# Last stage of a decoder step: the final norm with one prompt token per partition instead of one feature per partition

## The chip, the cores and the metric

The kernel runs on all 8 cores of one Trainium2 chip, one program on each, with no exchange between them. The time is the device time of the slowest core in microseconds (us). A core has TensorE (matmuls, its weight loads shown apart as PEld), VectorE (DVE), ScalarE (ACT), GpSimd (POOL) and SyncE (SP), which here issues nearly all transfers. Engines run their own instruction lists in order and meet at semaphores.

## The reference

One step of a decoder layer for two request groups with the same weights: a prompt of 1024 tokens and 8 samples of 8 new tokens. A mixer of four gated branches, cross attention over 256 memory tokens and a squared-ReLU MLP each add to x; then comes a last RMSNorm. Only the end matters here:

```
def rmsnorm(x, g):
    y = x * rsqrt(mean(x * x, axis=-1) + EPS)
    return y * g

x = x + square(relu(rmsnorm(x, norm_ffn_g) @ w1)) @ w2     # 1024 -> 4096 -> 1024
return rmsnorm(x, norm_f_g), ...                            # y_prompt, y_sample
```

Everything is float32.

## The kernel before

Each core takes 128 prompt tokens and one sample of 8 decode tokens: T = 136 columns. Activations lie feature-major: 1024 features are KT = 8 tiles of 128 partitions, tokens are the columns. A unit is one output tile of 128 features: 8 matmuls (32 in "f2") that accumulate into one of six PSUM banks, `bank(unit)`. Two further banks are AUX0 and AUX1. Every float32 matmul appears in the trace as two instructions. `is_done(unit)` is TensorE's semaphore that a unit is summed, `is_out(unit)` that another engine has read it out of its bank.

The order of the work is written out by hand, engine by engine, and each engine's block is a straight list. The stages are: branch projections, branch gates and projections ("p"), memory keys and values ("k", "v"), "mix", "q", attention ("ss", "st", "sv", "o"), "xo", "f1" (32 units) and "f2" (8 units of 32 matmuls, lines 725 to 738). SP streams the weights in pairs of panels of 1024 KB into a ring of six buffers and six more (`extra`) that reuse memory of finished stages. Every load waits until the units that used the buffer before are done.

In f2, VectorE adds each finished unit to x2 (`residual`, L1122, result x3, which shares its memory with the first input and so reads x_in in the trace) and multiplies the tile by the gain of the last norm (`gain`, L1128, result h). ScalarE squares x3 (L854) and POOL adds up the squares over the tiles (L1287). For the last tile TensorE itself adds x2 by an identity matmul (L735) ahead of that unit's weights, so that ScalarE (L900) and VectorE (L1196) can read the sum straight from PSUM. Then a matmul with a matrix of ones sums the squares over the partitions (L633, L635) so that every partition holds each token's sum, ScalarE takes the root of 136 columns (L758), VectorE the reciprocal (L1199), and three multiplications scale h (L1203). SP stores parts 0 and 2 of y (L431), ScalarE part 1 (L903). The host turns y back to token-major.

Turns (transposes by TensorE, one instruction each, the tile as weights and the identity as moving data) occur in the attention stage, at lines 666, 674 and 692.

Of the kernel before, what the change touches and what calls it, by code (L numbers as in the profile page):

```python
# [65 lines left out]
KEY_SLOTS = 3  # L66
WARM_UP = 10
FIRST = 6
Y_TILES = (0, 3, 6, 8)
# [89 lines left out]
def build_program():  # L159
# [14 lines left out]
    y_d = dram_out("y", [P, KT, T])  # L174
# [83 lines left out]
    att = merged  # L258
    inv_ms = mrstd[:, 0:T]
    x3 = x[:, :, 0:T]  # L260

    def col(name, i=0):
        return cols[:, COLS[name] + i:COLS[name] + i + 1]
# [24 lines left out]
    x1_part, x2_part, x3_part = sem("x1_part"), sem("x2_part"), sem("x3_part")  # L288
    gained = sem("gained")
# [17 lines left out]
    x3_sq, x3_sum, x3_std, y_ready = (sem(n) for n in ("x3_sq", "x3_sum", "x3_std", "y_ready"))  # L307
    y_rstd = sem("y_rstd")
# [48 lines left out]

    def y_part(j):

        return slice(Y_TILES[j], Y_TILES[j + 1])  # L360

    AUX0, AUX1 = PS[:, BANKS, :], PS[:, BANKS + 1, :]

    with ctx, nc.Block() as block:

        @block.sync
        def _(sp):
            def home_is_free(i):

                if BEFORE[i] is not None:  # L370
                    for j in range(2):
                        sp.wait_ge(*has_left(2 * BEFORE[i] + j))
# [12 lines left out]
                if HOME_OF[i] >= HOME_MEM:  # L385
                    sp.wait_ge(*is_done(("v", KT - 1)))

            def pair(i):
                home_is_free(i)
                sp.dma_start(home(i), weights_d[i - FIRST // 2]).then_inc(home_in[HOME_OF[i]], 16)  # L390

            half = KT // 2

            def first(s, j):

                dst = home(j // 2).rearrange("p (b s c) -> p b s c", b=2, s=2)[:, j % 2, s, :]
                sp.dma_start(dst, first_d[s, j]).then_inc(first_in[s][j], 16)  # L397

            sp.dma_start(x[:, 0:half, :], x_d[0]).then_inc(x_in, 16)
            for j in range(FIRST):  # L400
                first(0, j)
            sp.dma_start(x[:, half:, :], x_d[1]).then_inc(x_in2, 16)
            for j in range(FIRST):
                first(1, j)
            for i in range(FIRST // 2, N_PAIRS):
                pair(i)
                if i == 4:
                    sp.dma_start(cols[:, KT:], cols_d[:, KT:]).then_inc(cols_in, 16)
# [20 lines left out]
            for j in (0, 2):  # L429
                sp.wait_ge(y_ready, j + 1)  # L430
                sp.dma_start(y_d[:, y_part(j), :], h[:, y_part(j), 0:T]).then_inc(outs, 16)  # L431
            sp.wait_ge(outs, 16 * 5)

        @block.tensor
        def _(pe):
# [189 lines left out]
                unit("mix", m, lambda k: merged[:, k, :], T)  # L625


            def mean_squares(out, part, sq_sem=None):

                pe.wait_ge(part, 1)  # L630
                if sq_sem is None:
                    return column_sums(out[:, 0:T], squares[:, 0, 0:T])
                mm(out[:, 0:T], ones[:, :], squares[:, 0, 0:T], start=True, stop=False)  # L633
                pe.wait_ge(sq_sem, KT)
                return mm(out[:, 0:T], ones[:, :], squares[:, KT - 1, 0:T], start=False, stop=True)  # L635

            values_part(0, 0)
            mean_squares(AUX0, x1_part).then_inc(x1_sum, 1)
# [82 lines left out]
            for n in range(FT):  # L721
                unit("f1", n, gained_x2 if n == 0 else lambda k: x3[:, k, :], T)
                if n == 0:
                    mean_squares(AUX0, x2_part).then_inc(x2_sum, 1)
            for m in range(KT):
                free(("f2", m))
                for j in range(4):
                    w = panel("f2", 4 * m + j)
                    for k in range(KT):
                        n = KT * j + k  # L730
                        if m == 0:
                            pe.wait_ge(hid_scaled, n + 1)
# [3 lines left out]
                        ins = mm(bank(("f2", m))[:, 0:T], w[:, k, :], hidden[:, n, :],  # L736
                                 start=n == 0 and m < KT - 1, stop=n == FT - 1)
                ins.then_inc(unit_done, 1)
            mean_squares(AUX1, x3_part, x3_sq).then_inc(x3_sum, 1)

        @block.scalar
        def _(act):
# [154 lines left out]
            for m in range(KT - 1):  # L897
                square(("f2", m), x3, m, x3_sq)
            act.wait_ge(*is_done(("f2", KT - 1)))
            f(squares[:, KT - 1, 0:T], bank(("f2", KT - 1))[:, 0:T], ACT.Square).then_inc(x3_sq, 1)  # L900
            root(rstd[:, 0:T], AUX1[:, 0:T], D_MODEL, x3_sum, x3_std)
            act.wait_ge(y_ready, 2)
            act.dma_start(y_d[:, y_part(1), :], h[:, y_part(1), 0:T]).then_inc(outs, 16)  # L903

        @block.vector
        def _(dve):
# [281 lines left out]
            for n in range(FT):  # L1188
                tile = hidden[:, n, :]
                dve.wait_ge(*is_out(("f1", n)))  # L1190
                v.tensor_tensor(tile, tile, tile, ALU.mult).then_inc(hidden_ready, 1)  # L1191
            for m in range(KT - 1):
                residual(("f2", m), x3, x2, m)
                gain(h, x3, m, "norm_f_g", ("f2", m))
            dve.wait_ge(x3_sq, KT)
            v.tensor_scalar(h[:, KT - 1, 0:T], bank(("f2", KT - 1))[:, 0:T], col("norm_f_g", KT - 1), None,  # L1196
                            ALU.mult).then_inc(gained, 1)
            dve.wait_ge(x3_std, 1)
            v.reciprocal(rstd[:, 0:T], rstd[:, 0:T]).then_inc(y_rstd, 1)  # L1199
            dve.wait_ge(y_rstd, 1)  # L1200
            dve.wait_ge(gained, 3 * KT)
            for j in range(3):
                v.tensor_tensor(h[:, y_part(j), 0:T], h[:, y_part(j), 0:T],  # L1203
                                over_tiles(rstd[:, 0:T], Y_TILES[j + 1] - Y_TILES[j]), ALU.mult).then_inc(y_ready, 1)

        @block.gpsimd
        def _(pool):
# [89 lines left out]
            add_squares(x3_sq, KT - 1, x3_part)  # L1297

    return nc

# [112 lines left out]
```

## Time and profile before

| | us |
|---|---|
| median of 3 runs | 419.54 |
| lowest and highest run | 396.92, 419.98 |
| the profiled execution | 396.9 |
| its span (slowest core, core 5) | 395.4 |
| spans of all cores | 391.8 to 395.4 |
| TensorE busy | 385.0 (97%) |
| VectorE, ScalarE, POOL busy | 152.5, 89.9, 64.6 |

The span goes from the first to the last instruction of a core. TensorE is busy nearly throughout; matmuls are pipelined, so the busy time of overlapping instructions isn't the sum of their lengths. The granted clock of TensorE reads 0.9 or more of full speed in every fortieth of the span but the second and the last, which read 0.8. The weight loads end about 40 us before the span does.

### The profile page before, as it was taken

Reading aid. Unit: us, or ns where it says so; the run is one execution under the profiler, and the core shown is the slowest. Engines: PE = TensorE matmul, PEld = TensorE weight load, DVE = VectorE, ACT = ScalarE, POOL = GpSimd, SP = SyncE. Lnnn points to the kernel's source line nnn. Section 1 sums busy time; section 2 is a strip of 40 time slices with the busy share of each in tenths; the row PEclk is TensorE's granted clock in tenths of the full one; section 3 lists DMA queues with packets and bytes.
Section 4 is the critical chain, followed back from the end, with each engine's and each line's share of the span. In section 5 each row is a group of like instructions: output and inputs, shape, how many; then the busy total and the mean of one; then the engine's idle time right before and its main releaser. Section 6 shows DMA issues by size and latency. Waiting matters only on the chain.

```text
span 395.4 us, 8582 instructions; the slowest of 8 cores (391.8 to 395.4 us)
## 1 busy us (share of the span) xinstructions
PE 385.0 (97%) x3101; PEld 375.5 (95%) x3101; DVE 152.5 (39%) x362; ACT 89.9 (23%) x209; POOL 64.6 (16%) x136
## 2 busy tenths in 40 slices
PE   7899999999999999999999999999999999999993
PEld 7799999999999988999999988999999999999993
DVE  2253798628926475333423256123111110100102
ACT  2021103334334483003011452311111112000000
POOL 0003785002000000132420000022222221000000
PEclk9899999999999999999999999999999999999998
DMA  7999999999999299699997989079999999850001
GB/s 191 299 318 325 331 333 329 320 340 334 340 340 322 72 307 326 234 279 288 259 307 260 288 264 348 39 219 269 322 327 338 344 338 351 284 204 2 1 2 56
DMA packets 17288, 103.28 MB, mean 261 GB/s; under 512 B 1984, under 2 KB 3392, under 8 KB 5472
## 3 DMA queue, kind: packets, MB, share of 16 engines
q1 hardware_dynamic: 16704, 102.53, 79.8%
q8 instruction: 26, 0.43, 0.4%
q10 hardware_dynamic: 544, 0.21, 0.2%
q14 instruction: 14, 0.11, 0.1%
HBM read 101.70 MB, written 1.03 MB: 260 GB/s over the span
## 4 chain that ended last, share of the span: by engine, by line
PE 94%; DMA 3%; SPq 1%; DVE 0%; issue 0%; ACT 0%; DVEq 0%; ACTq 0%
PE ps L456 53%; PE ps L736 15%; PE ps L609 8%; PE ps L585 4%; PE ps L569 4%; DMA ring<-first 3%; PE ps L483 2%; PE ps L570 2%; PE ps L586 2%; PE ps L621 1%; PE ps L701 1%; PE ps L651 1%; SPq L397 1%; PE ps L461 1%; PE ps L685 0%
## 5 line engine op out<-in xcount | busy, mean ns | idle before, releaser
L456 PE MATMUL ps<-h,ring 128*128 128x136 f32 (+2 forms) x640 | 76.8, 280 | 0.0
L456 PEld LDWEIGHTS ps<-h,ring 128*128 128x128 f32 x640 | 75.8, 189 | 0.2
L456 PE MATMUL ps<-h,extra 128*128 128x136 f32 (+1 forms) x384 | 45.6, 278 | 0.0
L456 PEld LDWEIGHTS ps<-h,extra 128*128 128x128 f32 x384 | 45.1, 189 | 0.0
L1003 DVE SCALAR_TENSOR_TENSOR conv<-d_ext,cols_s,conv 128x166 f32<-128x166 f32 x120 | 42.9, 430 | 0.0
L736 PE MATMUL ps<-big,ring 128*128 128x136 f32 x320 | 37.6, 279 | 0.0
L736 PEld LDWEIGHTS ps<-big,ring 128*128 128x128 f32 x320 | 37.3, 190 | 0.0
L456 PE MATMUL ps<-x_in,extra 128*128 128x136 f32 x256 | 30.1, 278 | 0.0
L456 PE MATMUL ps<-x_in,ring 128*128 128x136 f32 x256 | 30.0, 278 | 0.0
L456 PEld LDWEIGHTS ps<-x_in,extra 128*128 128x128 f32 x256 | 29.9, 189 | 0.0
L609 PE MATMUL ps<-branch,ring 128*128 128x136 f32 x256 | 29.8, 279 | 0.0
L456 PEld LDWEIGHTS ps<-x_in,ring 128*128 128x128 f32 x256 | 29.8, 189 | 0.0
L609 PEld LDWEIGHTS ps<-branch,ring 128*128 128x128 f32 x256 | 29.7, 190 | 0.1
L1287 POOL TENSOR_TENSOR squares<-squares 128x136 f32<-128x136 f32 x20 | 8.9, 445 | 120.6 <-ACT squares L854 120.6
L1191 DVE TENSOR_TENSOR big<-big 128x136 f32<-128x136 f32 x32 | 9.7, 303 | 47.0 <-ACT big L764 46.8
L456 PE MATMUL ps<-merged,ring 128*128 128x136 f32 x224 | 26.3, 279 | 0.0
L456 PEld LDWEIGHTS ps<-merged,ring 128*128 128x128 f32 x224 | 26.1, 190 | 0.0
L736 PE MATMUL ps<-big,extra 128*128 128x136 f32 x192 | 22.4, 279 | 0.0
L1296 POOL TENSOR_TENSOR big<-big,mrstd 128x136 f32<-128x136 f32 x32 | 15.1, 472 | 44.5 <-DVE big L1191 44.5
L736 PEld LDWEIGHTS ps<-big,extra 128*128 128x128 f32 x192 | 22.3, 190 | 0.0
L764 ACT ACTIVATE big<-ps 128x136 f32<-128x136 f32 x32 | 9.1, 284 | 50.0 <-PE ps L456 50.0
L1122 DVE TENSOR_TENSOR x_in<-ps,x 128x136 f32<-128x136 f32 x7 | 2.1, 300 | 47.0 <-PE ps L736 47.0
(196 smaller groups left out, 451.1 us busy)
## 6 DMA issues: line engine op xcount, KB each, us to landing
ring<-weights SPq DMA_DIRECT2D x63, 1024.0 KB, 11.2
extra<-weights SPq DMA_DIRECT2D x26, 1024.0 KB, 16.3
ring<-first SPq DMA_DIRECT2D x12, 256.0 KB, 9.0
big<-mem SPq DMA_DIRECT2D x1, 1024.0 KB, 25.2
k_cache_s<-k_cache SPq DMA_DIRECT2D x1, 1024.0 KB, 9.7
v_cache_s<-v_cache SPq DMA_DIRECT2D x1, 1024.0 KB, 12.4
x_in<-x SPq DMA_DIRECT2D x2, 332.0 KB, 6.6
mats_s<-mats SPq DMA_DIRECT2D x1, 608.0 KB, 26.3
```

What stands on the lines that cost most here:

```text
L456: ins = mm(bank((n, i))[:, 0:width], w[:, k, :], rhs(k), start=k == 0, stop=k == KT - 1)
L483: ins = mm(bank((n, c))[:, 0:TX], w[:, k, :], gx[:, k, :], start=k == 0, stop=k == KT - 1)
L569: mm(both, hi[:, k, :], mem_pair[:, :, k, :], start=k == 0, stop=False)
L570: ins = mm(out[:, 0:N_MEM], lo[:, k, :], mem_hi[:, k, :], start=False, stop=k == KT - 1)
L585: mm(both, mem_hi[:, k, rows], w[:, :, :, k, :], start=k == 0, stop=False)
L609: ins = mm(bank(("p", 2 * i + s))[:, 0:T], w[:, CT * s + c, :], branch[:, CT * b + c, :], start=c == 0, stop=c == CT - 1)
L736: ins = mm(bank(("f2", m))[:, 0:T], w[:, k, :], hidden[:, n, :], start=n == 0 and m < KT - 1, stop=n == FT - 1)
L764: f(dst, bank(unit)[:, 0:width], func, **kw).then_inc(out_sem(unit), 1)
L1003: ins = v.scalar_tensor_tensor(out=out, in0=seen, scalar=col("cconv_w", i * CT + c), in1=out, op0=ALU.mult, op1=ALU.add)
L1191: v.tensor_tensor(tile, tile, tile, ALU.mult).then_inc(hidden_ready, 1)
L1287: link(g_.tensor_tensor(squares[:, 0, 0:T], squares[:, 0, 0:T], squares[:, m, 0:T], ALU.add))
L1296: g_.tensor_tensor(hidden[:, n, :], hidden[:, n, :], inv_ms, ALU.mult).then_inc(hid_scaled, 1)
```

## The change

The prompt part of the last norm is worked out token-major. TensorE turns each x3 tile's 128 prompt columns into AUX0 and AUX1 (`last_turn`, L733 of the changed kernel), so that a partition holds one prompt token and its 1024 features lie along the columns. ScalarE squares 4, 3 and 1 turned tiles with a running sum along the columns (`token_squares`, three columns of `fin`), and takes one root per partition; VectorE multiplies the turned tiles by the gain (`token_gains`, from a gain that is loaded in 128 equal rows, 512 KB), takes one reciprocal per partition and scales. The last tile is scaled and multiplied by its gain in one instruction from PSUM. ScalarE scales and stores the first 448 columns of y, VectorE two parts of 224, SP stores two. The last tile's residual is added by VectorE as those of the other tiles; the identity matmul is gone.

The 8 decode tokens stay feature-major: their squares, a sum by ones (8 columns), root, reciprocal and one multiplication by POOL, and a store of their own of 32 KB. POOL no longer adds the squares of the last stage.

```
+            for j in (2, 1):                                            # SP
+                sp.wait_ge(y_ready, 3 - j)
+                sp.dma_start(y_d[:, y_part(j)], y[:, y_part(j)]).then_inc(outs, 16)
+            sp.wait_ge(ys_ready, 1)
+            sp.dma_start(ys_d, ys[:, :]).then_inc(outs, 16)
...
+            def last_turn(m):                                           # TensorE
+                pe.wait_ge(*is_out(("f2", m)))
+                turn(PS[:, BANKS + m // 4, (m % 4) * P:(m % 4 + 1) * P], x3[:, m, 0:TOK], ident).then_inc(x3_turned, 1)
...
-                        if m == KT - 1 and n == 0:
-                            mm(bank(("f2", m))[:, 0:T], ident, x2[:, m, :], start=True, stop=False)
+                        if m == KT - 1 and n == FT // 2:
+                            last_turn(KT - 2)
...
-            mean_squares(AUX1, x3_part, x3_sq).then_inc(x3_sum, 1)
+                if 0 < m < KT - 1:
+                    last_turn(m - 1)
+            pe.wait_ge(xs_part, 1)
+            mm(xs_mean, ones[:, :], part_sum[:, 0:DEC_L], start=True, stop=False)
+            last_turn(KT - 1)
+            pe.wait_ge(xs_sq, 2)
+            mm(xs_mean, ones[:, :], squares[:, KT - 1, TOK:T], start=False, stop=True).then_inc(xs_sum, 1)
...
+            def token_squares(turned, j, cols):                         # ScalarE
+                act.wait_ge(x3_turned, turned)
+                f(y_sq[:, cols], PS[:, BANKS:BANKS + 2, :].rearrange("p b t -> p (b t)")[:, cols], ACT.Square,
+                  accum_out=fin[:, j:j + 1]).then_inc(x3_sq, 1)
...
+            f(fin[:, 4:5], fin[:, 2:3], ACT.Sqrt, bias=fin[:, 3:4], scale=1.0 / D_MODEL).then_inc(x3_std, 1)
+            root(rstd[:, 0:DEC_L], xs_mean, D_MODEL, xs_sum, xs_std)
+            act.wait_ge(y_rstd, 1)
+            f(y[:, y_part(0)], y[:, y_part(0)], ACT.Copy, scale=fin[:, 5:6]).then_inc(y_left, 1)
+            act.wait_ge(y_left, 1)
+            act.dma_start(y_d[:, y_part(0)], y[:, y_part(0)]).then_inc(outs, 16)
```

SP's queue gets the gain's load behind the store of mem_v and ahead of the weight loads that follow:

```
                     sp.dma_start(v_d, vals[0:OWN_MEM, 0, :]).then_inc(v_stored, 16)
+                    sp.wait_ge(*is_done(("o", KT - 1)))
+                    sp.dma_start(gain_f, gain_d).then_inc(gain_in, 16)
```

TensorE's list at the end of f2, before (`big` is the MLP's hidden tile, `ring` the weights); the last unit ends in the row ahead of L633:

```order
L736 MATMUL ps<-big,ring 128x136 [waits home_in5]
L736 MATMUL ps<-big,ring 128x136 x7
L633 MATMUL ps<-squares,ones 128x136 [waits x3_part]
L635 MATMUL ps<-squares,ones 128x136 [waits x3_sq]
L364 UNCONDITIONAL_BRANCH
```

The same place in the changed kernel, from the middle of the last unit on (`mats_s` holds the identity, x_in is x3):

```order
L733 MATMUL ps<-mats_s,x_in 128x128 [waits home_in5,evacuated0]
L745 MATMUL ps<-big,ring 128x136 x8
L745 MATMUL ps<-big,ring 128x136 [waits home_in5]
L745 MATMUL ps<-big,ring 128x136 x7
L751 MATMUL ps<-part_sum,ones 128x8 [waits xs_part]
L733 MATMUL ps<-mats_s,x_in 128x128 [waits evacuated1]
L754 MATMUL ps<-squares,ones 128x8 [waits xs_sq]
```

A turn stands in the middle of the last unit, and behind it the turn of the last tile waits for VectorE's residual (evacuated1). The two column sums over 136 columns became two over 8.

VectorE's list from the last unit on, before:

```order
L1196 TENSOR_SCALAR h<-ps,cols_s 128x136 [waits x3_sq]
L1199 RECIPROCAL rstd<-rstd 128x136 [waits x3_std]
L1203 TENSOR_TENSOR h<-h,rstd 128x3x136 [waits y_rstd,gained]
L1203 TENSOR_TENSOR h<-h,rstd 128x3x136
L1203 TENSOR_TENSOR h<-h,rstd 128x2x136
```

And in the changed kernel, from the product of turned tiles 4 to 6 with the gain on (`wide` holds y and the gain):

```order
L1230 TENSOR_TENSOR wide<-ps,wide 128x384 [waits x3_sq]
L1242 TENSOR_TENSOR fin<-fin 128x1
L1243 TENSOR_SCALAR fin<-fin 128x1 [waits dve_step]
L1151 TENSOR_TENSOR x_in<-ps,x 128x136 [waits unit_done]
L1224 TENSOR_SCALAR h<-x_in,cols_s 128x8 [waits evacuated1]
L1247 RECIPROCAL fin<-fin 128x1 [waits x3_std]
L1250 SCALAR_TENSOR_TENSOR wide<-ps,fin,wide 128x128 [waits y_rstd]
L1253 RECIPROCAL rstd<-rstd 128x8 [waits xs_std]
L1256 TENSOR_SCALAR wide<-wide,fin 128x224 [waits gained]
L1256 TENSOR_SCALAR wide<-wide,fin 128x224
```

The residual of the last tile (L1151) is now VectorE's, behind the work on turned tiles 4 to 6; the reciprocal goes from 136 columns to one, and a second one of 8 columns for the decode tokens stands ahead of the two scalings.

## Rows read from the trace of the kernel before

**Rows 1.** The page's head: span, instructions, and the spans of the eight cores.
```profile
span 395.4 us, 8582 instructions; the slowest of 8 cores (391.8 to 395.4 us)
```
**Rows 2.** Spans and granted clocks: a core that shares the next latest end.
```profile
core 3: 392.8 us, clock 0.994
```
**Rows 3.** The chain of waits from 355 us on: start, length, engine and line.
```profile
380.57 0.23 PE ps L735 x2
380.80 7.43 PE ps L736 x64
...
388.31 0.29 ACT squares L900
...
388.74 0.48 PE ps L635 x2
...
389.31 0.38 ACT rstd L758
...
389.78 1.01 DVE rstd L1199
...
390.96 0.58 DVE h L1203
```
**Rows 4.** Line 431, SP's stores: ns least/median/most, first and last start; landing times.
```profile
L431 SPq DMA_DIRECT2D y<-h x2: 390/395/400, 391.6 to 392.5; - x2
...
DMA to landing us min/median/max: 2.2/2.4/2.6
```
**Rows 5.** Transfers of the span: count, KB each, median us from issue to landing.
```profile
y<-h ACTq DMA_DIRECT2D x1, 204.0 KB, 2.5
y<-h SPq DMA_DIRECT2D x1, 136.0 KB, 2.6
...
cols_s<-cols ACTq DMA_DIRECT2D x1, 4.0 KB, 4.3
```
**Rows 6.** TensorE in order of time, 243 to 244.3 us: start, length, line.
```profile
243.25 0.38 PE L674 MATMUL ps<-mats_s,probs_s 128*128 128x128 f32 x2
...
243.70 0.28 PE L586 MATMUL ps<-w_second,mem_pair 128*128 128x256 f32 x1
243.82 0.40 PE L585 MATMUL ps<-w_second,mem_pair 128*128 128x512 f32 x1
244.05 0.28 PE L586 MATMUL ps<-w_second,mem_pair 128*128 128x256 f32 x1
```
**Rows 7.** Busy time in f2: PE, PEld, DVE, ACT, POOL, clock, DMA, GB/s.
```profile
345.00:384.00 39.00, 39.00 (x340) 39.00 (x339) 2.96 (x10) 1.59 (x5) 2.27 (x5) 1.00 0.15 55
```
**Rows 8.** VectorE's groups by shape: busy us, mean ns, idle before.
```profile
L1122 DVE TENSOR_TENSOR x_in<-ps,x 128x136 f32<-128x136 f32 x7 | 2.1, 300 | 47.0 <-PE ps L736 47.0
...
L1161 DVE TENSOR_SCALAR wide<-wide,soft 128x256 f32<-128x256 f32 x4 | 1.1, 349 | 0.1
...
L1165 DVE RECIPROCAL soft<-soft 128x1 f32<-128x1 f32 x1 | 0.2, 157 | 0.0
```
**Rows 9.** ScalarE's groups by shape.
```profile
L764 ACT ACTIVATE merged<-ps 128x128 f32<-128x128 f32 x8 | 2.2, 278 | 1.4 <-PE ps L701 1.4
...
L896 ACT ACTIVATE soft<-eps 128x1 f32<-128x1 f32 x1 | 0.2, 203 | 0.0
```
**Rows 10.** SP's queue in order of time, 215 to 365 us.
```profile
270.24 8.72 SPq L390 DMA_DIRECT2D extra<-weights  x6
```
**Rows 11.** Transfers between 235 and 300 us, columns as in rows 5.
```profile
extra<-weights SPq DMA_DIRECT2D x6, 1024.0 KB, 12.4
```
**Rows 12.** TensorE in order of time, 268 to 281 us.
```profile
276.62 4.56 PE L456 MATMUL ps<-x_in,ring 128*128 128x136 f32 x38
```
**Rows 13.** ScalarE in order of time, 233.6 to 234.7 us: activations with running sums.
```profile
233.71 0.48 ACT L873 ACTIVATE wide<-ps,soft 128x256 f32<-128x256 f32 x1
234.07 0.21 ACT L873 ACTIVATION_READ_ACCUMULATOR wide<-ps,soft 128x1 f32 x1
```
**Rows 14.** The page's costliest groups: POOL's product in f1.
```profile
L1296 POOL TENSOR_TENSOR big<-big,mrstd 128x136 f32<-128x136 f32 x32 | 15.1, 472 | 44.5 <-DVE big L1191 44.5
```

More of the change, by code:

```diff
@@ L68 @@
 FIRST = 6
-Y_TILES = (0, 3, 6, 8)
+Y_COLS = (0, 448, 672, 1024)
 PANELS = [(n, c) for c in range(CT) for n in ("da", "db")]
@@ L173, in build_program @@
     kc_d, vc_d = dram_in("k_cache", [P, KT, N_MEM]), dram_in("v_cache", [P, MT, D_MODEL])
-    y_d = dram_out("y", [P, KT, T])
+    gain_d = dram_in("norm_f", [P, D_MODEL])
+    y_d, ys_d = dram_out("y", [P, D_MODEL]), dram_out("ys", [P, KT * DEC_L])
     states_d = dram_out("states", [P, STATES])
@@ L260, in build_program @@
     x3 = x[:, :, 0:T]
+    y, y_sq, gain_f = (wide[:, i * D_MODEL:(i + 1) * D_MODEL] for i in range(3))
+    fin, ys = sb("fin", [P, 6]), sb("ys_s", [P, KT * DEC_L])
     def col(name, i=0):
@@ L287, in build_program @@
     cv_part, cv_sq_part, d_part, d_sq_part = (sem(n) for n in ("cv_part", "cv_sq_part", "d_part", "d_sq_part"))
-    x1_part, x2_part, x3_part = sem("x1_part"), sem("x2_part"), sem("x3_part")
-    gained = sem("gained")
+    x1_part, x2_part, xs_part = sem("x1_part"), sem("x2_part"), sem("xs_part")
+    gained, gain_in = sem("gained"), sem("gain_in")
     v_stored, states_packed, keys_packed = sem("v_stored"), sem("states_packed"), sem("keys_packed")
@@ L306, in build_program @@
     hidden_ready = sem("hidden_ready")
-    x3_sq, x3_sum, x3_std, y_ready = (sem(n) for n in ("x3_sq", "x3_sum", "x3_std", "y_ready"))
-    y_rstd = sem("y_rstd")
+    x3_turned, x3_sq, x3_bias, x3_std, y_rstd, y_left, y_ready = (sem(n) for n in (
+        "x3_turned", "x3_sq", "x3_bias", "x3_std", "y_rstd", "y_left", "y_ready"))
+    xs_sq, xs_sum, xs_std, ys_rstd, ys_ready = (sem(n) for n in ("xs_sq", "xs_sum", "xs_std", "ys_rstd", "ys_ready"))
     dve_step, pool_step, act_step = sem("dve_step"), sem("pool_step"), sem("act_step")
@@ L358, in y_part @@
     def y_part(j):
-        return slice(Y_TILES[j], Y_TILES[j + 1])
+        return slice(Y_COLS[j], Y_COLS[j + 1])
+    xs_mean = bank(("f2", 2))[:, 0:DEC_L]
     AUX0, AUX1 = PS[:, BANKS, :], PS[:, BANKS + 1, :]
@@ L428, in _ @@
                     sp.dma_start(v_d, vals[0:OWN_MEM, 0, :]).then_inc(v_stored, 16)
[L429 to L432, printed above, removed]
+                    sp.wait_ge(*is_done(("o", KT - 1)))
[5 more added lines that the diff above has]
+            sp.dma_start(ys_d, ys[:, :]).then_inc(outs, 16)
+            sp.wait_ge(outs, 16 * 6)
         @block.tensor
@@ L625, in _, with mean_squares @@
                 unit("mix", m, lambda k: merged[:, k, :], T)
-            def mean_squares(out, part, sq_sem=None):
+            def mean_squares(out, part):
                 pe.wait_ge(part, 1)
[L631 to L635, printed above, removed]
+                return column_sums(out[:, 0:T], squares[:, 0, 0:T])
             values_part(0, 0)
@@ L732, in _ @@
                             pe.wait_ge(hid_scaled, n + 1)
-                        if m == KT - 1 and n == 0:
-                            mm(bank(("f2", m))[:, 0:T], ident, x2[:, m, :], start=True, stop=False)
+                        if m == KT - 1 and n == FT // 2:
+                            last_turn(KT - 2)
                         ins = mm(bank(("f2", m))[:, 0:T], w[:, k, :], hidden[:, n, :],
-                                 start=n == 0 and m < KT - 1, stop=n == FT - 1)
+                                 start=n == 0, stop=n == FT - 1)
                 ins.then_inc(unit_done, 1)
-            mean_squares(AUX1, x3_part, x3_sq).then_inc(x3_sum, 1)
+                if 0 < m < KT - 1:
[5 more added lines that the diff above has]
+            mm(xs_mean, ones[:, :], squares[:, KT - 1, TOK:T], start=False, stop=True).then_inc(xs_sum, 1)
         @block.scalar
@@ L896, in _ @@
             f(soft[:, 0, 0:1], eps[:, :], ACT.Sqrt)
[L897 to L903, printed above, removed]
+            def token_squares(turned, j, cols):
+                act.wait_ge(x3_turned, turned)
+                f(y_sq[:, cols], PS[:, BANKS:BANKS + 2, :].rearrange("p b t -> p (b t)")[:, cols], ACT.Square,
+                  accum_out=fin[:, j:j + 1]).then_inc(x3_sq, 1)
+            token_squares(4, 0, slice(0, 4 * P))
+            act.wait_ge(*is_out(("f2", KT - 2)))
+            f(squares[:, 0:KT - 1, TOK:T], x3[:, 0:KT - 1, TOK:T], ACT.Square).then_inc(xs_sq, 1)
+            token_squares(KT - 1, 1, slice(4 * P, (KT - 1) * P))
+            act.wait_ge(*is_out(("f2", KT - 1)))
+            f(squares[:, KT - 1, TOK:T], x3[:, KT - 1, TOK:T], ACT.Square).then_inc(xs_sq, 1)
+            token_squares(KT, 2, slice((KT - 1) * P, KT * P))
+            act.wait_ge(x3_sq, 3)
+            act.wait_ge(x3_bias, 1)
+            f(fin[:, 4:5], fin[:, 2:3], ACT.Sqrt, bias=fin[:, 3:4], scale=1.0 / D_MODEL).then_inc(x3_std, 1)
[4 more added lines that the diff above has]
+            act.dma_start(y_d[:, y_part(0)], y[:, y_part(0)]).then_inc(outs, 16)
         @block.vector
@@ L1191, in _, with decode_gain, token_gains @@
                 v.tensor_tensor(tile, tile, tile, ALU.mult).then_inc(hidden_ready, 1)
+            def decode_gain(m):
+                dve.wait_ge(*is_out(("f2", m)))
+                v.tensor_scalar(h[:, m, TOK:T], x3[:, m, TOK:T], col("norm_f_g", m), None, ALU.mult).then_inc(gained, 1)
+            def token_gains(j, cols):
+                dve.wait_ge(x3_sq, j + 1)
+                v.tensor_tensor(y[:, cols], PS[:, BANKS:BANKS + 2, :].rearrange("p b t -> p (b t)")[:, cols],
+                                gain_f[:, cols], ALU.mult).then_inc(gained, 1)
@@ L1192, in _ @@
+            dve.wait_ge(gain_in, 16)
             for m in range(KT - 1):
                 residual(("f2", m), x3, x2, m)
[L1194 to L1197, printed above, removed]
+                decode_gain(m)
+                if m == 5:
+                    token_gains(0, slice(0, 4 * P))
+            dve.wait_ge(xs_sq, 1)
@@ L1198, in _ @@
+            feature_sum(part_sum[:, 0:DEC_L], squares[:, 0:KT - 1, TOK:T], xs_part)
+            token_gains(1, slice(4 * P, (KT - 1) * P))
+            link(v.tensor_tensor(fin[:, 3:4], fin[:, 0:1], fin[:, 1:2], ALU.add))
+            v.tensor_scalar(fin[:, 3:4], fin[:, 3:4], 1.0 / D_MODEL, EPS, ALU.mult, ALU.add).then_inc(x3_bias, 1)
+            residual(("f2", KT - 1), x3, x2, KT - 1)
+            decode_gain(KT - 1)
             dve.wait_ge(x3_std, 1)
-            v.reciprocal(rstd[:, 0:T], rstd[:, 0:T]).then_inc(y_rstd, 1)
+            v.reciprocal(fin[:, 5:6], fin[:, 4:5]).then_inc(y_rstd, 1)
@@ L1200, in _ @@
             dve.wait_ge(y_rstd, 1)
[L1201 to L1204, printed above, removed]
+            last = slice((KT - 1) * P, KT * P)
+            v.scalar_tensor_tensor(out=y[:, last], in0=AUX1[:, 3 * P:], scalar=fin[:, 5:6], in1=gain_f[:, last],
+                                   op0=ALU.mult, op1=ALU.mult)
@@ L1206, in _ @@
+            dve.wait_ge(xs_std, 1)
+            v.reciprocal(rstd[:, 0:DEC_L], rstd[:, 0:DEC_L]).then_inc(ys_rstd, 1)
+            dve.wait_ge(gained, 3 * KT + 2)
+            for part in (slice(Y_COLS[2], last.start), y_part(1)):
+                v.tensor_scalar(y[:, part], y[:, part], fin[:, 5:6], None, ALU.mult).then_inc(y_ready, 1)
         @block.gpsimd
@@ L1296, in _ @@
                 g_.tensor_tensor(hidden[:, n, :], hidden[:, n, :], inv_ms, ALU.mult).then_inc(hid_scaled, 1)
-            add_squares(x3_sq, KT - 1, x3_part)
+            pool.wait_ge(ys_rstd, 1)
+            pool.wait_ge(gained, 3 * KT + 2)
+            g_.tensor_tensor(ys[:, :].rearrange("p (k t) -> p k t", k=KT), h[:, :, TOK:T],
+                             rstd[:, 0:DEC_L].unsqueeze(1).broadcast_to([P, KT, DEC_L]), ALU.mult).then_inc(ys_ready, 1)
     return nc
@@ L1392, in token_major @@
         return a.transpose(2, 1, 0).reshape(a.shape[2], -1)
-    y = [token_major(r[c]["y"]) for c in range(CORES)]
+    y_sample = np.stack([token_major(r[c]["ys"].reshape(P, KT, DEC_L)) for c in range(CORES)])
     last = CORES - 1
@@ L1409 @@
     kv = (1, 1, N_MEM, HEADS, HEAD_DIM)
-    return (np.concatenate([t[0:TOK] for t in y])[None], np.stack([t[TOK:] for t in y]), pool_p, sconv_p, cconv_p,
+    return (np.concatenate([r[c]["y"] for c in range(CORES)])[None], y_sample, pool_p, sconv_p, cconv_p,
             mem_k.reshape(kv), mem_v.reshape(kv), pool_s, sconv_s, cconv_s,
```

1 line of the change is left out of this document (added).

## Prediction

> **What bounds the kernel now.** I began with the head of the page: the slowest core's span is 395.4 us, and the cores lie between 391.8 and 395.4 [rows 1]. The kernel's own time for this execution is 396.9, so 1.5 us lie around the span. It is also the lowest of the three runs shown and stands 5.4% under their median of 419.54; sum and range below are on the scale of the profiled execution. Seven cores end by 392.8 [rows 2]; core 5, the profiled one, is the outlier.
>
> The chain of waits was read next, for where the span ends. TensorE is on it without a gap until the last matmul of the last unit of "f2", which ends at 380.80 + 7.43 = 388.23 [rows 3]. Call that zero. Behind it come, one after the other, a square on ScalarE, a column sum on TensorE, a root on ScalarE, a reciprocal of 136 columns on VectorE (1.01 us), and the scalings [rows 3], then the stores. SP issues two of the three, the last at 392.5, that is at 4.3 [rows 4]; it lands 2.6 later, at 6.9, ScalarE's own store 2.5 after its issue [rows 5], and the span closes at 7.17, some 0.3 behind it. So 388 us of the span belong to TensorE and 7.2 us are tail. The change can pay in two places only: in what it puts into TensorE's stream, and in the 7.2 us. Even a tail of nothing would be 1.8% of the time.
>
> **TensorE's stream.** Eight turns (128x128 transposes) are added, seven ahead of zero: m = 0 to 5 behind the units m + 1, and m = 6 in the middle of unit 7. The two-instruction identity matmul that added x2 inside unit 7 goes: 0.23 us back [rows 3]. Turns exist in the attention stage. Two of them stand between matmuls: from the first turn to the second matmul behind it 243.70 - 243.25 = 0.45 us, where the same pair of matmuls without turns takes 244.05 - 243.82 = 0.23 [rows 6]. So 0.22 for two, 0.11 for one. A lone turn could expose its whole length, 0.38 - 0.11 = 0.27 [rows 6]; below 0.11 I see no reason. I take 0.11, since the row is the same instruction in the same surroundings: 7 x 0.11 - 0.23 = **+0.5 us**. The turns wait for nothing: each one's tile was added by VectorE a whole unit (7.4 us) earlier, and VectorE is busy for 2.96 of 39 us there, ScalarE for 1.59 [rows 7], which is also the cover for the small decode gains, the squares of four and of three turned tiles, the gain products and the decode squares: all are queued in program order ahead of residual 7, and the last group (the squares of 384 columns, the product with the gain, two one-column operations), at most 2 us by the lengths in [rows 7 to 9], starts at the middle of unit 7 and has 3.7 us. Without that cover, residual 7 would be late by what is left over, and everything behind it.
>
> **The gain's load.** SP issues 512 KB more behind the store of mem_v, ahead of six weight loads that begin at 270.24 [rows 10]. It waits for the last "o" unit. Between that and the first ring pair of f1, which starts at 276.62 [rows 12], TensorE has eight units of xo and four of f1, each of 16 instructions of 4.56 / 38 = 0.12: "o" was over by 254, and SP doesn't stand there. The loads behind it come later by half a weight pair. A pair (1024 KB) is used up in 32 such instructions, 3.8 us, and the queue keeps up with that: at most 1.9 us later. The first of these loads lands about 12.4 after its issue [rows 11], at 283; TensorE works through six ring pairs from 276.62 on, until 299, before it needs it. Sixteen us of cover: cost nothing.
>
> **The tail, from zero.** Each step is a release and a duration. VectorE adds residual 7: release 0.08 as ScalarE's in [rows 3], then 0.30 [rows 8]: 0.38. TensorE turns the tile: release 388.74 - 388.60 = 0.14, turn 0.27: 0.79. Meanwhile the small matmul over the decode sums is done. ScalarE squares 128 columns: release 0.09 (389.31 against 389.22) [rows 3], 0.28 [rows 9]; its accumulator is read in an instruction of 0.21 that starts 0.36 into an activation of 0.48 [rows 13], so 0.09 more: 1.25. Root of one column with two semaphores: 0.17, as VectorE's scalings needed (390.96 against 390.79) [rows 3], and 0.20 [rows 9]: 1.62. Reciprocal of one column: 0.09 and 0.16 [rows 8]: 1.87. It replaces the one of 1.01. Scaled last tile: 0.10 and 0.30 as the residual [rows 8]: 2.27; reciprocal of eight columns: 0.2, between 0.16 and 1.01: 2.47; two scalings of 224 columns at 0.35, the row of 256 [rows 8]: 2.82 and 3.17. SP issues at 2.9, 3.3 and, for the decode tokens, at 3.7, each issue taking 0.40 [rows 4]. POOL's product for them begins at 2.6 and has 64 columns, with 0.47 for 136 [rows 14], so SP is the later one. ScalarE's 448 columns, at worst 3.5 x 0.28 = 1.0, are ready by 3.0; a store issued there lands at 5.5 [rows 5], before the last. The end is the third SP store: 3.7 + landing + 0.3. For the landing the rows give 2.2 to 2.6 for stores of 136 and 204 KB [rows 4]; I take 2.2, since it is only 32 KB and comes last. It has rows of 256 bytes, and no store of such rows is in this trace: the nearest is a load of 4 KB, 4.3 us [rows 5], the far bound; 2.2 is the near one. So 6.2 against 7.17: **-1.0 us**.
>
> The Trainium skill speaks against that store (DMA: Bandwidth & Descriptors, Specifications): under 512 bytes the DMA engine reads, modifies and writes, so such a store would be off its line rate. By that rule the late store among the rivals below is the likelier case; no row here shows a store of such rows.
>
> Sum: +0.5 - 1.0 = -0.5, so 394.9 of span and **396.4 us**.
>
> **The rivals.**
> *Lone turns break the stream.* Each turn stands alone between two matmuls, with another tile as weights and a semaphore to wait for, and shows its 0.27: 7 x 0.27 - 0.23 = +1.7, net +0.7: 397.6, slower than before. It decides from (1.0 + 0.23) / 7 = 0.17 per turn. For it: no lone turn lies in the trace's matmul stream at full rate. Against: the pair cost 0.11 each with the same change of weights.
> *The decode store lands late.* It is the last to be issued, in 256-byte rows. With 4.3 us the end comes at 8.3: +1.1 + 0.5 = +1.6, 398.5. It decides from a landing of 2.2 + 0.5 = 2.7. Against: the 4.3 was taken beside the first weight loads, and 32 KB is little.
> *The start-up of one core goes away.* Core 5 came in 2.6 us after the next; another execution may lack this. 392.8 - 0.5 + 1.5 = 393.8. For it: seven of eight cores are there. Against: the slowest of eight counts, and some core is often late.
> *The gain's load delays the weights.* 1.9 us if the sixteen us of cover were gone: 398.3. Nothing in the trace speaks for it.
> That the change doesn't do what it says is excluded by the instruction order, which shows the turns and the one-column roots in place.
>
> **How the numbers follow.** Forecast 0.50, lone turns 0.15, late decode store 0.13, start-up 0.15, late weights 0.02, others 0.05. The likeliest gives 396.4. The range goes from the start-up case, 393.8, to the late store with a little of the turns' bound, 398.8; both bounds together (+1.6 + 1.2 = 399.7) are left out. A step of 2%, 7.9 us, is about what a measurement of this kernel can tell from no change. It exceeds the whole tail, so faster gets 0.01; slower by that would need a wait that none of the cases has: 0.03. Within 2%: 0.96.
>
> **What would show it.** In the profile after: a turn's step beside f2's matmuls (0.11 or 0.27), and unit 7 without the identity matmul; no idle of TensorE before the last matmul; square, root and reciprocal within 1.9 us of it; three SP issues from 2.9 to 4.1; the landing of the 32 KB store (2.2 or above 2.7). The prediction is wrong if TensorE waits for a turn's tile, if residual 7 starts late behind the queued VectorE work, or if a store other than the decode tokens' ends the span.

## The result, and the profile after

The changed kernel took 419.42 us (median of 8 runs, 419.23 to 419.81). The kernel before, measured beside it, took 408.23 in the median of 8 runs, of which four lay between 394.77 and 396.92 and four between 419.54 and 419.98. The ratio is 1.060, interval 1.057 to 1.064: slower by 6%, where 396.4 was forecast, in a range to 398.8. This ratio sets the four short runs of before, in which the cores kept their clock, against two runs of after in which a pair of cores on each die had lost it, since none of the eight runs of after was without such a pair.

The profile page of after (core 0, the slowest), its head and two rows of the 40 slices:

```profile
span 417.7 us, 8606 instructions; the slowest of 8 cores (390.8 to 417.7 us)
...
PE   8999999999999999999999999999999999999994
...
PEclk9888888888888888899999999999999999999999
```

Against [rows 1] the span is 22 us longer, TensorE is as full as before, and its granted clock reads 8 in slices 2 to 17. The spans and mean granted clocks by core:

```profile
core 0: 417.7 us, clock 0.926
core 1: 417.5 us, clock 0.925
core 2: 391.4 us, clock 0.996
core 3: 391.5 us, clock 0.997
...
core 5: 391.6 us, clock 0.998
...
```

Two cores took 26 us more than the six others, which run the same program and end by 391.6, core 5 last; the six lie below core 3 of before [rows 2] and even below its fastest core (391.8). Core 0 in stretches (PE, PEld, DVE, ACT, POOL busy, granted clock, DMA share, GB/s):

```profile
11.00:12.00 1.00, 1.00 (x9) 1.00 (x9) 0.03 (x1) 0.04 (x1) 0.00 (x0) 1.00 1.04 334
12.00:12.50 0.50, 0.50 (x5) 0.50 (x5) 0.50 (x3) 0.50 (x1) 0.00 (x0) 0.92 1.00 279
12.50:13.00 0.50, 0.50 (x5) 0.50 (x4) 0.50 (x3) 0.22 (x1) 0.00 (x0) 0.81 0.91 315
...
100.00:160.00 60.00, 60.00 (x427) 59.62 (x426) 32.32 (x65) 20.99 (x40) 2.10 (x7) 0.81 0.55 173
...
168.00:172.00 4.00, 4.00 (x23) 3.56 (x22) 1.97 (x3) 2.85 (x6) 0.00 (x0) 0.81 1.04 340
172.00:176.00 4.00, 4.00 (x23) 3.50 (x23) 2.79 (x4) 1.84 (x2) 0.00 (x0) 0.92 0.99 332
176.00:180.00 4.00, 4.00 (x25) 3.48 (x24) 1.92 (x2) 0.28 (x1) 0.00 (x0) 1.00 1.02 334
```

The clock falls between 12.0 and 12.5 us, while TensorE is busy, from full speed (the 2.4 GHz level) to 0.81 of it, and comes back between 172 and 176 us, with TensorE just as busy: some 161 us. No instruction that the change adds or alters has run by 12 us (what may differ there is where arrays lie in memory): the first difference in any engine's list is the gain's load, which waits for the last "o" unit; the others lie in f2. The price in TensorE's groups by shape (busy us, mean ns), first core 0, then core 2, which kept its clock:

```profile
L465 PE MATMUL ps<-h,extra 128*128 128x136 f32 x288 | 41.4, 313 | 0.0
L745 PE MATMUL ps<-big,ring 128*128 128x136 f32 x320 | 37.7, 279 | 0.0
```
```profile
L745 PE MATMUL ps<-big,ring 128*128 128x136 f32 x320 | 37.7, 279 | 0.0
L465 PE MATMUL ps<-h,extra 128*128 128x136 f32 x288 | 34.5, 278 | 0.0
```

Matmuls of the early stages (L465) cost 41.4 us in place of 34.5; f2 (L745), where the change is, costs the same on both.

The Trainium skill names such a limit (TensorE: Matmul & The Clock Gate, Seeing it yourself): a peak-current limiter takes TensorE of a whole die to 13/16, 0.81, and holds it while the load lasts. The level agrees with the 0.81 here. Its extent doesn't: cores 2 and 3, on the same die as 0 and 1, kept 0.996, and the clock came back between 172 and 176 us with TensorE as busy as before.

**A core at full clock.** Core 2 answers [rows 3]. Its chain of waits (start, length, engine and line):

```profile
369.99 0.11 PE ps L733
370.10 7.42 PE ps L745 x64
377.52 0.11 PE ps L733
377.63 3.71 PE ps L745 x32
381.34 0.11 PE ps L733
381.45 3.72 PE ps L745 x32
...
385.26 0.31 DVE x_in L1151
385.57 0.14 issue
385.71 0.32 PE ps L733
...
386.11 0.38 ACT wide L915 x2
...
386.62 0.30 ACT fin L927
...
387.02 0.17 DVE fin L1247
```

TensorE is on it without a gap until 385.17, the zero of the prediction; each turn (L733) is a step of 0.11. Behind zero stand residual, turn, square with its sum, root and the reciprocal of one column. VectorE's and SP's rows behind that, in order of time, and the landings (KB, median us):

```profile
387.29 0.35 DVE L1250 SCALAR_TENSOR_TENSOR wide<-ps,fin,wide 128x128 f32<-128x128 f32 x1
387.55 0.19 DVE L1253 RECIPROCAL rstd<-rstd 128x8 f32<-128x8 f32 x1
387.66 0.53 DVE L1256 TENSOR_SCALAR wide<-wide,fin 128x224 f32<-128x224 f32 x2
...
388.03 0.82 SPq L438 DMA_DIRECT2D y<-wide  x2
388.94 0.51 SPq L440 DMA_DIRECT2D ys<-ys_s  x1
```
```profile
y<-wide SPq DMA_DIRECT2D x1, 112.0 KB, 2.5
ys<-ys_s SPq DMA_DIRECT2D x1, 32.0 KB, 2.2
```

The tail is 391.4 - 385.17 = 6.23 us, with 7.17 before [rows 3]. Cores 4 and 6 of after, read the same way, have 6.4 and 6.3, cores 0, 2, 4 and 6 of before 7.1 to 7.5. So on a core that keeps its clock the kernel does what was forecast, and the 6% lie elsewhere.

### The profile page after: what moved, and what is told of

It reads as the page before. It is cut to its first block, busy times and chain, and to the rows that moved or that the text cites. A ratio compares the mean times of both kernels' runs of the same rounds, so it can differ in the third digit from the quotient of the medians.

```text
span 417.7 us, 8606 instructions; the slowest of 8 cores (390.8 to 417.7 us)
## 1 busy us (share of the span) xinstructions
PE 410.3 (98%) x3107; PEld 401.2 (96%) x3107; DVE 148.0 (35%) x369; ACT 90.4 (22%) x211; POOL 66.4 (16%) x131
## 4 chain that ended last, share of the span: by engine, by line
PE 98%; issue 0%; DVE 0%; ACT 0%; POOLq 0%; DVEq 0%; ACTq 0%
PE ps L465 56%; PE ps L745 14%; PE ps L618 7%; PE ps L578 4%; PE ps L492 4%; PE ps L594 4%; PE ps L579 2%; PE ps L595 2%; PE ps L470 2%; PE ps L630 1%; PE ps L706 1%; PE ps L656 1%; PE ps L514 0%; PE ps L733 0%; PE ps L543 0%
## 5 line engine op out<-in xcount | busy, mean ns | idle before, releaser
L465 PE MATMUL ps<-h,ring 128*128 128x136 f32 (+2 forms) x640 | 89.2, 308 | 0.0
L465 PEld LDWEIGHTS ps<-h,ring 128*128 128x128 f32 x640 | 88.2, 216 | 0.2
L465 PE MATMUL ps<-h,extra 128*128 128x136 f32 (+1 forms) x384 | 54.8, 314 | 0.0
L465 PEld LDWEIGHTS ps<-h,extra 128*128 128x128 f32 x384 | 54.3, 222 | 0.0
L1032 DVE SCALAR_TENSOR_TENSOR conv<-d_ext,cols_s,conv 128x166 f32<-128x166 f32 x120 | 38.1, 391 | 0.0
L745 PE MATMUL ps<-big,ring 128*128 128x136 f32 x320 | 37.7, 279 | 0.0
L745 PEld LDWEIGHTS ps<-big,ring 128*128 128x128 f32 x320 | 37.4, 190 | 0.0
L465 PE MATMUL ps<-x_in,extra 128*128 128x136 f32 x256 | 30.1, 278 | 0.0
L465 PE MATMUL ps<-x_in,ring 128*128 128x136 f32 x256 | 30.0, 278 | 0.0
L465 PEld LDWEIGHTS ps<-x_in,extra 128*128 128x128 f32 x256 | 29.9, 189 | 0.0
L465 PEld LDWEIGHTS ps<-x_in,ring 128*128 128x128 f32 x256 | 29.8, 189 | 0.0
L465 PE MATMUL ps<-merged,ring 128*128 128x136 f32 x224 | 26.3, 279 | 0.0
L465 PEld LDWEIGHTS ps<-merged,ring 128*128 128x128 f32 x224 | 26.1, 190 | 0.0
L745 PE MATMUL ps<-big,extra 128*128 128x136 f32 x192 | 22.6, 279 | 0.0
L745 PEld LDWEIGHTS ps<-big,extra 128*128 128x128 f32 x192 | 22.4, 190 | 0.0
L779 ACT ACTIVATE wide<-ps,cols_s 128x136 f32<-128x136 f32 x32 | 12.0, 374 | 45.8 <-PE ps L465 45.7
L1151 DVE TENSOR_TENSOR x_in<-ps,x 128x136 f32<-128x136 f32 x8 | 2.4, 301 | 49.5 <-PE ps L745 49.5
```

Of the source, the lines that this page charges most:

```text
L465: ins = mm(bank((n, i))[:, 0:width], w[:, k, :], rhs(k), start=k == 0, stop=k == KT - 1)
L779: f(dst, bank(unit)[:, 0:width], func, **kw).then_inc(out_sem(unit), 1)
L1032: ins = v.scalar_tensor_tensor(out=out, in0=seen, scalar=col("cconv_w", i * CT + c), in1=out, op0=ALU.mult, op1=ALU.add)
```

## The experiments

Three theories. **A**: the change is worth about -0.5 us; a pair of cores falls to 0.81 in some executions of either kernel, and the eight of after had bad luck. **B**: the change brings the fall (by the added load or input, by other memory addresses or by other timing). **C**: TensorE's unbroken start brings it, and a short gap there prevents it; in the profile above, core 0 waited for nothing from its first matmul on data at 5.9 us to the fall and core 1 for 0.40 us, while in the pair that kept its clock core 2 waited 0.78 and core 3 0.17. The runs came in four sets, each with the kernel before measured beside. Below, a fall means at least one pair of cores with a mean granted clock under 0.96. The falls took whole pairs, (0,1), (2,3), (4,5) or (6,7); in one pair the two cores stood at 0.959 and 0.961, on either side of that bound.

### First set: the change again, the load alone, the start

The changed kernel as it is:

> The changed kernel once more, beside the kernel before. Theory A (the lowered clock of a pair of cores, granted 0.81 from 12 to 173 us, comes by itself, whatever the tail does): the cores that keep the full clock have spans of 390.5 to 392.5 us, 0.5 to 1.0 us under those of the kernel before, and pairs at 0.81 turn up in some executions of either kernel, about as often. Theory B (the change brings the lowered clock about): a pair at 0.81 and 419 us in every execution of the changed kernel, and in half or fewer of the kernel before in the same session.

Measured: 419.58 us (8 runs, 419.26 to 420.72), 8 of 8 with a fall, 16 of 32 pairs. But before beside it had 419.88 (11 runs, 419.37 to 420.92), also 11 of 11 with a fall, 20 of 44 pairs. Cores at full clock: median 391.55 (32 of them) against 392.0 (48), that is -0.45; cores with a fall 417.6 against 418.1, again -0.5.

The kernel before with nothing of the change but the gain's load and the wait of VectorE for it:

```diff
+                    sp.wait_ge(*is_done(("o", KT - 1)))
+                    sp.dma_start(gain_f, gain_d).then_inc(gain_in, 16)
...
+            dve.wait_ge(gain_in, 16)
             for m in range(KT - 1):
```

> The kernel before with nothing of the change but the further input and its load of 512 KB behind the store of mem_v; nothing reads the gain. Theory A: cores at the full clock have the spans of the kernel before within 0.3 us (the load has sixteen us of cover), and pairs at 0.81 are as frequent as without it. Theory B with the input as its cause (another placement in HBM, so the first loads land earlier): pairs at 0.81 in nearly every execution, 419 to 420 us. The rival of late weights: +1.9 us on every core.

Measured: 419.73, ratio 0.9997 (0.997 to 1.003); cores at full clock 391.9 against 392.0. The load costs nothing. Its profile shows the same fall in a program whose arithmetic is that of before (cores 2 and 3; spans, then core 2 in stretches):

```profile
core 1: 392.4 us, clock 0.994
core 2: 418.0 us, clock 0.926
core 3: 417.9 us, clock 0.925
```
```profile
13.00:14.00 1.00, 1.00 (x9) 1.00 (x8) 1.00 (x3) 0.10 (x1) 0.00 (x0) 1.00 0.60 178
14.00:14.50 0.50, 0.50 (x5) 0.50 (x4) 0.50 (x1) 0.00 (x0) 0.00 (x0) 0.82 0.95 352
...
172.00:176.00 4.00, 4.00 (x23) 3.56 (x22) 2.77 (x4) 1.66 (x2) 0.00 (x0) 0.87 1.01 330
176.00:180.00 4.00, 4.00 (x25) 3.48 (x24) 2.03 (x3) 0.47 (x1) 0.00 (x0) 1.00 1.00 365
```

It falls at 14 and returns near 175, 161 us again. For theory C, the changed kernel with a gap in the start, and with no matmuls ahead of the data:

```diff
                         if j == 0:
                             pe.wait_ge(gx_ready, k + 1)
+                        if s == 0 and j == 3 and k == 2:
+                            pe.wait_ge(x_in2, 16)
```

> The changed kernel with one wait more in TensorE's start: behind 14 of the first 24 matmuls on real data it waits for the second half of x, which lands near 12 us; about 1 us of idle on every core. If dense work of both cores of a pair in the first 12 us is what brings the clock to 0.81 (theory C), no pair is at 0.81 and every execution takes 394 to 395 us, 1 us above the changed kernel's full-clock cores. If the lowering has nothing to do with the start's gaps: pairs at 0.81 as often as without the pause, 419 to 421 us.

```diff
-WARM_UP = 10
+WARM_UP = 0
```

> The changed kernel without the ten warm-up matmuls on ones ahead of the data. TensorE then starts on real data at the lower of its two clock levels, so the first matmuls take twice as long: 1 to 3 us later at the end, 392 to 394 us of span on cores at the full clock. By theory C the first 12 us are less dense and no pair falls to 0.81: 394 to 396 us. If the start's density does not matter, pairs at 0.81 stay, 420 to 422 us.

Measured: with the gap 395.67 (6 runs), 5 of 6 without a fall, ratio 0.942 (0.938 to 0.946); without the first ten matmuls 420.57, 7 of 8 with a fall. TensorE's rows show the gap, 1.85 us of waiting for x_in, here beside the changed kernel without it (from the fourth set; this core kept its clock, and waits 1.06 us for weights at that place):

```profile
10.52 0.80 PE L494 MATMUL ps<-wide,ring 128*128 128x166 f32 x4 [0.64 <-DMA ring<-first]
13.17 6.46 PE L494 MATMUL ps<-wide,ring 128*128 128x166 f32 x44 [1.85 <-DMA x_in<-x]
```
```profile
7.80 2.44 PE L492 MATMUL ps<-wide,ring 128*128 128x166 f32 x16
11.30 7.02 PE L492 MATMUL ps<-wide,ring 128*128 128x166 f32 x48 [1.06 <-DMA ring<-first]
```

It cost 1.3 us on cores at full clock (392.8). Theory C fits this set: 5 of 6 without a fall, against 1 of 33 in the four kernels without the gap. It did not stay so.

### Second set: the gap elsewhere, and spare turns

The wait two tiles earlier in both kernels (`k == 0`), the wait at the end of the first group of the branch projections in the changed one (for `x_std`), and the early wait with seven turns into an unused bank put into the f2 of before:

> The kernel before with a pause in TensorE's start: behind 12 of the first 24 matmuls on real data (two matmuls earlier than in the shorter pause) it waits for the second half of x; 1.4 to 2.2 us of idle. Theory C (work without a gap in both cores of a pair up to 12 us brings the clock to 0.81): no pair at 0.81 in the kernel before either, 395.5 to 397 us, 1 to 2 us above its full-clock spans of 391.9 plus 1.5; against the kernel before beside it, where it has a pair at 0.81, -5.5%. If the pause helped only together with the changed tail: 419 to 421 us.

> The changed kernel with the longer pause. With the clock of both held at full, this against the kernel before with the same pause is the change alone: by my prediction's sum 0.5 us less, by the spans of full-clock cores so far 0.5 to 0.7 us less; by the rival of turns that show their whole length 0.7 us more. 395 to 396.5 us; no pair at 0.81.

```diff
                         column_sums(AUX0[:, 0:TX], part_sum[:, 0:TX]).then_inc(x_sum, 1)
+                        pe.wait_ge(x_std, 1)
```

> The changed kernel with a pause of 0.5 to 0.8 us behind the clock's fall instead of ahead of it: at the column sum near 17.5 us TensorE waits for the root that ScalarE takes of it. Theory C: too late, pairs at 0.81 in most executions, 420 to 421 us. If a gap anywhere in the start raises the clock again, or if the shorter work as such counts: 394 to 396 us.

```diff
+                        if m == KT - 1 and n == FT // 2:
+                            spare_turn(KT - 2)
...
+                if 0 < m < KT - 1:
+                    spare_turn(m - 1)
```

> The kernel before with the longer pause and seven turns of x3 tiles in the stream of f2 at the places of the change; nobody reads them, the tail is the one of before. Turns at 0.11 each as predicted: 0.8 us above the kernel before with the same pause. Turns that show their whole 0.27: 1.9 us above.

Measured, medians: 399.08, 422.02, 420.15 and 400.31 us, beside 419.33 for before. Runs without a fall: 7 of 12, 6 of 13, 5 of 12 and 6 of 11, against 14 of 34 for before. Theory C had no fall with the early gap in either kernel, and missed: on this chip the gap decides little or nothing. Cores at full clock have 394.1 and 393.6 with the early gap, so the change alone gives -0.5 again. With the turns added to the first of them, they have 395.0: +0.9 for seven turns, where seven of 0.11 give 0.8 and seven of 0.27 give 1.9. These cores lie over 3 us apart within one run (393.9 to 397.3 in the profiled one), so the firmer reading is the step of one turn in the chain of waits there (core 0):

```profile
356.15 0.11 PE ps L730
356.26 7.42 PE ps L745 x64
363.67 0.11 PE ps L730
```

### Third set: the chip of the first set again

The changed kernel, the same with the wait of the first set, the kernel before with that wait, and the changed kernel with the early wait, each word for word as run or shown above:

> The changed kernel unaltered, on whichever chip this falls, to count pairs of cores at 0.81 beside the kernel before. So far: 20 of 44 pairs of the kernel before and 16 of 32 of the changed one on one chip, 29 of 136 of the kernel before on another. Theory A: shares that agree within their spread here too (with 30 to 50 pairs each, within 0.2 of each other), and full-clock cores 0.4 to 0.6 us shorter than before. Theory B: a share at least 0.2 higher in the changed kernel.

> The changed kernel with the short pause (14 of 24 matmuls, then the wait for the second half of x) once more. Theory C: pairs at 0.81 in at most one of eight executions whichever chip it is, 394.5 to 397 us. If the short pause worked by that chip alone: as many pairs at 0.81 as in the kernel without it.

> The kernel before with the short pause. Against the changed kernel with the same pause on the same chip this gives the change alone at full clock: 0.4 to 0.6 us above it on cores at the full clock. Theory C: pairs at 0.81 as rare as there, 395 to 397.5 us.

> The changed kernel with the longer pause (12 of 24 matmuls, then the wait), beside the short one on the same chip. Theory C: no pair at 0.81 with either. If the place of the pause matters (the longer one had a pair at 0.81 in 7 of 13 executions on a chip where the kernel before had one in 20 of 34): more pairs than with the short one; full-clock cores 0.8 us later than with the short one.

Measured: the changed kernel 394.6 us (12 runs, 9 without a fall), before 394.93 (17 runs, 14 without), ratio 0.998 (0.996 to 1.001). The three with a gap: 420.74, 420.94 and 421.26, without a fall in 1 of 7, 1 of 7 and 1 of 8. The first set is turned round, on the same chip: the two unaltered kernels, which had fallen in 19 of 19 runs, now fell in 6 of 29, and the wait that had kept the clock came with a fall in 19 of 22. Cores at full clock have 391.6 in the changed kernel and 392.0 in before, and 392.8 and 393.1 with the same wait: -0.4 and -0.3 for the change, the second a little less than the 0.4 to 0.6 expected. With the early wait they have 394.6, which is 1.8 above the later one where 0.8 was expected. The gap is there as before; core 6 of the changed kernel with the wait, in stretches:

```profile
12.00:13.00 1.00, 0.13 (x1) 0.16 (x2) 0.17 (x1) 0.18 (x1) 0.00 (x0) 1.00 1.07 354
13.00:16.00 3.00, 3.00 (x22) 3.00 (x23) 2.36 (x5) 0.58 (x1) 0.00 (x0) 1.00 1.03 320
16.00:20.00 4.00, 4.00 (x27) 4.00 (x26) 0.00 (x0) 0.00 (x0) 0.00 (x0) 0.87 1.03 341
```

TensorE is mostly idle from 12 to 13 us, is busy from 13 on, and its clock falls in the stretch from 16 to 20. So a fall comes in spite of the gap: theory C, as a rule about the code, falls.

### Fourth set: identical copies

Two copies of the changed kernel and two of it with the wait, on a third chip:

> The changed kernel, unaltered, run beside an identical copy of itself and beside two identical copies of it with the wait for x_in2 behind 14 of the first 24 matmuls. If the code decides whether a pair of cores falls to 0.81 (the change brings it, or the wait prevents or brings it), the two copies show the same share of executions with a fall, and differ from the two copies with the wait. If the share belongs to a kernel as it is loaded for a set of runs, or to the moment, two copies differ as much from each other as from those with the wait. In either case cores at full clock have spans near 391.5 us, an execution without a fall takes 393.6 to 396.4, and one with a fall 418.7 to 421.

> The changed kernel with the wait for x_in2 behind 14 of the first 24 matmuls. By the theory that the code decides: the same share of executions with a fall as its copy, and another than the two copies without the wait. By the theory that the share comes with the load of a kernel or the moment: any share, also one unlike its copy's. Cores at full clock: 392.8 us, 1.3 above those of the kernel without the wait.

> The changed kernel, unaltered, as in the first copy. Code decides: the same share of executions with a fall as there. Load or moment: any share. Cores at full clock: 391.5 us.

> The changed kernel with the wait, as in its first copy. Code decides: the same share of executions with a fall as there. Load or moment: any share. Cores at full clock: 392.8 us.

| fourth set | median us | runs without a fall | cores at full clock | ratio |
|---|---|---|---|---|
| before | 394.95 | 27 of 35 | 391.9 | |
| changed, copy 1 | 393.62 | 10 of 11 | 391.4 | 0.9986 (0.9968 to 1.0005) |
| changed, copy 2 | 394.57 | 11 of 12 | 391.4 | 0.9990 (0.9970 to 1.0010) |
| with the wait, copy 1 | 396.36 | 12 of 12 | 392.7 | 1.0041 (1.0018 to 1.0064) |
| with the wait, copy 2 | 396.11 | 12 of 12 | 392.8 | 1.0039 (1.0014 to 1.0065) |

Copies of one kernel agree within this set, though with falls this rare that says little. But the same two kernels gave 0 of 8 and 5 of 6 without a fall in the first set, 9 of 12 and 1 of 7 in the third, 21 of 23 and 24 of 24 in the fourth. What decides it besides the code was not found. Theory B, as a rule about the change, falls: in each of the three sets with both unaltered kernels they fell about alike (8 of 8 and 11 of 11; 3 of 12 and 3 of 17; 2 of 23 and 8 of 35). Theory A stands for the change: -0.3 to -0.5 us in every comparison of cores at full clock. It is too small for the ratios of whole runs, whose intervals include 1. For the first result theory A leaves 8 of 8 beside 4 of 8 to chance, or to something that differs between kernels within a set; that is argued, not shown. As the wait parted two kernels by more than that, once for and once against, it isn't excluded that the changed kernel, as it ran in that one set, fell more readily than the kernel beside it. No version here beats the others reliably: the wait costs 1.3 us where the clock holds and isn't sure to hold it.

## Why the prediction was wrong, point by point

**The step that failed** is in the first paragraph: "sum and range below are on the scale of the profiled execution". The runs shown there were 396.92, 419.54 and 419.98, so two of three stood on another scale, and the text saw the 5.4% and went on. It had no case for a core held at 0.81 of its clock. That term measures 417.6 - 391.5 = 26 us, fifty times the forecast difference, and it decides the time whenever one of the four pairs has it. On the scale of the two long runs the forecast was 419.54 - 0.5 = 419.0, and the eight runs gave 419.23 to 419.81. A case "a pair of cores falls" with the odds of the three runs shown would have had the range reach 420. What brings a fall in a given run stays open.

**Turns**: right. 0.11 each in the chain, in the changed kernel and as spare turns in before; TensorE's part of the chain in f2 has no gap. The rival of lone turns falls.

**The gain's load**: right, 0.9997 alone.

**The cover in unit 7**: right. The last group runs from 381.45 to 383.11, 1.7 us for "at most 2", and VectorE then idles 2.15 us until residual 7:

```profile
382.96 0.15 DVE L1243 TENSOR_SCALAR fin<-fin 128x1 f32<-128x1 f32 x1
385.26 0.30 DVE L1151 TENSOR_TENSOR x_in<-ps,x 128x136 f32<-128x136 f32 x1 [2.15 <-PE ps L745]
```

**The tail**: right in sum, 6.23 against 6.2, with small errors that cancel. The root of one column ended at 1.75 after zero, not 1.62, mostly as its row was 0.29 and not 0.20; the scaled last tile ended at 2.47 in place of 2.27. The two scalings of 224 columns overlapped, 0.53 for both in place of 0.70, and gave it back: SP's last issue came at 3.77, forecast 3.7.

**The decode store**: landed in 2.2 us, the near bound. By the rule of the Trainium skill that the prediction weighed (DMA: Bandwidth & Descriptors, Specifications) it would have been off its line rate; this trace shows no price of 256-byte rows that counts here, 2.2 us for 32 KB beside 2.5 for 112 KB in rows of 896 bytes. That rival, which needed 2.7, falls.

**The start-up of one core** was underrated at 0.15. In the third and fourth set the changed kernel's runs without a fall have a median of 394.1 (30 runs, 393.35 to 396.61), those of before 394.7 (41 runs). The profiled execution of before, 396.9 with core 5 late by 2.6 us, was thus near the upper end and not the usual one; the sum set out from it and ended 2.3 too high even at full clock. The difference of the medians, -0.6, is close to the forecast one. TensorE's rows of before, core 5 and then core 2, show where the late core lost its time:

```profile
15.91 5.30 PE L483 MATMUL ps<-wide,ring 128*128 128x166 f32 x24 [1.88 <-DMA ring<-first]
```
```profile
17.99 3.56 PE L483 MATMUL ps<-wide,ring 128*128 128x166 f32 x24
```

Core 5 waited 1.88 us for its first weights, and its granted clock then read 0.50, the 1.2 GHz level, from 17 to 20 us, so 24 instructions took 5.30 us in place of 3.56. Its column sum behind them began at 21.05 us, that of core 2 at 17.71: nearly all of the 3.4 us between their spans. The same is seen with the early gap: in its profile of the third set core 1 waited 3.45 us, read 0.50 from 14 to 16 us and ended at 395.7, core 0 waited 2.45, kept 1.00 and ended at 393.0.

So the change does what was worked out, some -0.5 us, and the time given for it was wrong, because a clock that is lost or kept per pair of cores outweighs it.

## What to carry to other kernels

If the runs shown of a kernel lie in two groups, find what parts them (granted clock by core first) before any sum, and give each group a case with its odds; a sum on one of them forecasts a difference, not a time. Compare cores at the same granted clock: so read, the change gave -0.3 to -0.5 us in every set, while the median of the kernel before moved by 25 from set to set. And do not take a cure from one set of runs: the wait that gave 0.94 in one came with falls in 12 of 14 in another.

## What the runs showed of the hardware

- The clock falls by pairs of neighbouring cores, (0,1), (2,3), (4,5), (6,7), from 1.00 to 0.81, while the other pair of the die may keep 1.00. In the seven profiles with a fall (22 cores) it falls 12.1 to 17.3 us into the span, reckoned from the granted clock in stretches of 1 us; later with the gap (16.6 to 17.3) than in the unaltered changed kernel (12.1 to 14.5).
- In these profiles it returns 158.7 to 161.5 us later with TensorE as busy as before, and the two cores of a pair agree on that length within 0.1 us. Some single runs lost less or more: a pair at a mean clock of 0.959 with a span of 407, and 466.09 us with a pair at 0.814, which is nearly the whole span. In all seven runs above 425 us both pairs of one die had fallen.
- On some cores the granted clock read 0.50 for some microseconds after a wait in the start: from 17 to 20 us on core 5 of before, after 1.88 us of waiting. Another core (0, changed kernel with the early wait) waited 2.45 us and kept 1.00.
- The same chip went from 0 of 11 runs of before without a fall to 14 of 17 in a later set.
- A float32 transpose of 128x128 between full-rate matmuls, with a semaphore to wait for, shows 0.11 us of its 0.27 in the chain of waits.
